# Moving expert-weight conversions between stages, and scaling the last two tiles on ScalarE

### Which function is being tuned?

```python
p_d = softmax(q1 k1) - lam * softmax(q2 k2)          # group A: 4 heads, differential, rotary, chunk mask
p_f = softmax(q k / 8 + cum_logf[t] - cum_logf[s])   # group B: 8 heads, forgetting attention, causal
x   = x + concat(A, B) @ w_out
hm  = rmsnorm(x, norm_ffn_g)                         # x * rsqrt(mean(x^2) + eps) * g, then the router picks experts
for e in range(16):
    a = silu(hm @ w_gate[e]) * (hm @ w_up[e])        # w_gate, w_up: 1024 x 512; w_down: 512 x 1024
    y = y + combine[:, e] * (a @ w_down[e])
out = rmsnorm(x + y, norm_final_g)
```

### What was edited?

It moves transfers of `turn_weights` to other stages: 44 in the sweep (24 before), 84 in the differential attention (64), 64 in the projections (44) and none in the forgetting attention (60). In the projections the wait before transfer k becomes that for key product k // 2 + 1. The last two of the 16 norms have the scaling of their halves on ScalarE (`scaled`), behind all its other work of the stage, and only the multiplication by the gains on GpSimd. The loads of the projection weights (`fetch_wf`) keep their places relative to the attention, every 7th transfer in place of every 5th.

```diff
--- before.py
+++ after.py
@@ -641,7 +641,8 @@
                                     e.wait_ge(moved, 2 * k - 2)
                                 e.tensor_tensor(out=rot[k % 2][0][:], in0=tAc, in1=tBs, op=ALU.subtract).then_inc(roped, 1)
                                 e.tensor_tensor(out=rot[k % 2][1][:], in0=tBc, in1=tAs, op=ALU.add).then_inc(roped, 1)
-                                turn_weights(e, k)
+                                for i in range(44 * k // NJOB, 44 * (k + 1) // NJOB):
+                                    turn_weights(e, i)
 
                         @block.tensor
                         def _(e):
@@ -792,14 +793,14 @@
                                 e.dma_start(out=w[:, c, :], in_=w_cols(w_in[:, col:col + 512])[:, c, :]).then_inc(wf_in[k // 4], 16)
 
 
+                            for k in range(84):
+                                e.wait_ge(s["powered"], NS * k // 84 + 1)
+                                turn_weights(e, 44 + k)
+                                if k % 7 == 2:
+                                    fetch_wf(k // 7)
                             for k in range(64):
-                                e.wait_ge(s["powered"], NS * k // 64 + 1)
-                                turn_weights(e, 24 + k)
-                                if k % 5 == 2 and k < 60:
-                                    fetch_wf(k // 5)
-                            for k in range(44):
-                                e.wait_ge(k_done, 32 * k // 44 + 1)
-                                turn_weights(e, 88 + k)
+                                e.wait_ge(k_done, k // 2 + 1)
+                                turn_weights(e, 128 + k)
 
                         @block.scalar
                         def _(e):
@@ -1228,7 +1229,8 @@
                                     half = slice(512 * hf, 512 * hf + 512)
                                     if hf:
                                         e.wait_ge(hmb_ok, 2 * p + 1)
-                                    e.tensor_scalar(out=hmf[:], in0=x2t[tk][:, half], scalar1=ssc[:, tk:tk + 1], scalar2=None, op0=ALU.mult).then_inc(hmf_ok, 1)
+                                    if p < 14:
+                                        e.tensor_scalar(out=hmf[:], in0=x2t[tk][:, half], scalar1=ssc[:, tk:tk + 1], scalar2=None, op0=ALU.mult).then_inc(hmf_ok, 1)
                                     e.wait_ge(hmf_ok, 2 * p + hf + 1)
                                     e.tensor_tensor(out=hmb[:, half], in0=hmf[:], in1=gbf[:, half], op=ALU.mult).then_inc(hmb_ok, 1)
 
@@ -1242,10 +1244,6 @@
                                 e.dma_start(out=wo[:, c, :], in_=w_out[:, c, :]).then_inc(wo_in, 16)
                             normed = 0
                             for g in range(52, NS):
-                                for k in range(60):
-                                    if 52 + (NS - 52) * k // 60 == g:
-                                        e.wait_ge(s["powered"], g + 1)
-                                        turn_weights(e, 132 + k)
                                 for i in range(1, 4):
                                     if g == end_of(i):
                                         e.wait_ge(s["scored"], g)
@@ -1294,6 +1292,14 @@
                                 e.wait_ge(logged2, p + 1)
                                 e.activation(out=ssc[:, tk:tk + 1], in_=ssc[:, tk:tk + 1], func=AF.Exp, scale=-0.5).then_inc(rooted, 1)
 
+                            def scaled(p):
+                                tk = tile_at(p)
+                                e.wait_ge(rooted, p + 1)
+                                for hf in range(2):
+                                    e.wait_ge(hmb_ok, 2 * p + hf)
+                                    e.activation(out=hmf[:], in_=x2t[tk][:, 512 * hf:512 * hf + 512], func=AF.Copy,
+                                                 scale=ssc[:, tk:tk + 1]).then_inc(hmf_ok, 1)
+
                             for kind, n, _ in order["ACT"]:
                                 if kind == "exp":
                                     power(n)
@@ -1301,6 +1307,8 @@
                                     square(n)
                                 else:
                                     root(n)
+                            scaled(14)
+                            scaled(15)
 
                         @block.vector
                         def _(e):
```

### What did one profiled run look like?

The page is one execution under the profiler, slowest core; times in us unless marked ns, Lnnn a source line. Parts: engine busy times, 40 slices in busy tenths (PEclk is TensorE's granted clock), DMA queues, the critical chain, the costliest instruction groups (busy, mean ns, idle before and its releaser), DMA issues. The chain is left out here.

```text
span 1420.9 us, 31976 instructions; the slowest of 8 cores (1386.9 to 1420.9 us)
## 1 busy us (share of the span) xinstructions
PE 1172.3 (83%) x11239; PEld 656.0 (46%) x11239; DVE 720.2 (51%) x1604; ACT 757.0 (53%) x1034; POOL 437.2 (31%) x500
## 2 busy tenths in 40 slices
PE   0799998999999999998998989888549899998300
PEld 0344453665666654444554444444324355566200
DVE  2466663365555664113454466787643233332288
ACT  2244443999999962225998899973111122121132
POOL 0144434111111111111114143544653355555210
PEclk9999998999999999999999999989759999999755
DMA  9665553566656567777579765773154679999597
GB/s 191 135 140 136 125 129 52 71 81 76 78 75 81 79 79 97 85 84 123 124 114 135 133 110 90 127 142 88 40 186 165 245 240 307 288 306 302 188 317 323
DMA packets 75678, 209.16 MB, mean 147 GB/s; under 512 B 12539, under 2 KB 19579, under 8 KB 67328
## 3 DMA queue, kind: packets, MB, share of 16 engines
q0 software_dynamic: 55936, 153.14, 54.0%
q1 hardware_dynamic: 19584, 53.92, 12.8%
HBM read 240.85 MB, written 84.41 MB: 229 GB/s over the span
## 5 line engine op out<-in xcount | busy, mean ns | idle before, releaser
L1278 ACT ACTIVATE s_PTf<-pair 128x1024 bf16<-128x1024 f32 (+1 forms) x288 | 269.9, 1002 | 33.8 <-PE pair L379 21.6
L360 ACT ACTIVATE s_PT<-pair 128x1024 bf16<-128x1024 f32 (+1 forms) x288 | 261.5, 1034 | 7.6 <-PE pair L379 7.2
L379 PE MATMUL pair<-s_QT,s_KT 64*128 64x256 bf16 (+1 forms) x2304 | 229.2, 275 | 23.1 <-ACT s_PTf L1278 11.4
L953 PE MATMUL bank<-s_V,s_PT 128*128 128x129 bf16 x2240 | 178.2, 222 | 7.1 <-DVE s_PT L370 5.7
L953 PEld LDWEIGHTS bank<-s_V,s_PT 128*128 128x128 bf16 x2240 | 128.6, 98 | 66.8 <-issue 66.6
L1537 PE MATMUL bank<-s_Vp,s_PTf 128*128 128x65 bf16 x2240 | 123.7, 199 | 12.4 <-issue 5.7
L379 PEld LDWEIGHTS pair<-s_QT,s_KT 64*128 64x128 bf16 x2304 | 75.5, 94 | 124.4 <-issue 90.4
L1537 PEld LDWEIGHTS bank<-s_Vp,s_PTf 128*128 128x128 bf16 x2240 | 89.1, 100 | 74.7 <-issue 74.4
L325 PE MATMUL bank<-s_Oflat,s_hT 128*128 128x512 bf16 x512 | 121.5, 381 | 0.0
L1321 DVE TENSOR_TENSOR s_Vp<-s_V,s_eb 128x1040 bf16<-128x1040 bf16 (+1 forms) x80 | 95.3, 1227 | 2.3 <-PEq L776 2.1
L325 PE MATMUL bank<-s_wdb,s_aT 128*128 128x512 bf16 (+3 forms) x368 | 86.8, 388 | 9.9 <-DVE s_wo L1909 2.6
(11 more groups left out here) (294 smaller groups left out, 1940.6 us busy)
## 6 DMA issues: line engine op xcount, KB each, us to landing
s_Oflat<-xb SPq DMA_DIRECT2D x36, 512.0 KB, 5.0
wg_scratch<-wg POOLq DMA_DIRECT2D x64, 256.0 KB, 5.8
wu_scratch<-wu POOLq DMA_DIRECT2D x64, 256.0 KB, 5.5
wd_scratch<-wd POOLq DMA_DIRECT2D x64, 256.0 KB, 5.4
s_xT<-xT SPq DMA_DIRECT2D x16, 512.0 KB, 5.8
out<-s_xgT SPq DMA_DIRECT2D x16, 512.0 KB, 9.9
hm_scratch<-s_hmb SPq DMA_DIRECT2D x16, 256.0 KB, 2.6
s_wdb<-ys_scratch POOLq DMA_DIRECT2D x4, 1024.0 KB, 23.9
```

Source lines behind the costliest of these rows:

```text
L360: e.activation(out=PT[:, g % RING, :].rearrange("p (z n) -> p z n", z=2)[:, :, 0:n], in_=pairs[g % 2][:, :].rearrange("p (z n) -> p z n", ...
L379: mm = e.matmul(out=banks[2 * (g % 2) + z][:, k * 256:(k + 1) * 256 - q0], lhsT=KT[64 * z:64 * z + 64, kb // 8, st["d"], (kb % 8) * 128:(k ...
L953: mm = e.matmul(out=banks[4 + 2 * (u % 2) + z][:, q * 129:(q + 1) * 129], lhsT=PT[:, g % RING, at0:at0 + 128], rhs=V[:, st["kb"] + k, st[" ...
L1278: e.activation(out=PT[:, g % RINGF, :].rearrange("p (z n) -> p z n", z=2)[:, :, 0:n], in_=pairs[g % 2][:, :].rearrange("p (z n) -> p z n", ...
```

### How long did it take before?

| | |
|---|---|
| time, median of 3 runs (lowest, highest) | 1460.14 us (1419.5, 1498.99) |
| the profiled execution's own time | 1422.46 us |
| its span, slowest of 8 cores | 1420.9 us (the cores: 1386.9 to 1420.9) |
| TensorE matmuls, busy | 1172.3 us (83%) |
| ScalarE, busy | 757.0 us (53%) |
| VectorE, busy | 720.2 us (51%) |
| GpSimd, busy | 437.2 us (31%) |

### What happened to the run time?

Change in run time: +0.92%.

| | before | after |
|---|---|---|
| time, median (lowest, highest), 4 runs each | 1439.82 us (1417.77, 1498.99) | 1443.09 us (1430.85, 1520.58) |
| the profiled execution's own time, its span | 1422.46, 1420.9 us | 1432.47, 1430.8 us |
| the middle one of the 8 cores' spans | 1398.7 us | 1414.5 us |

The changed kernel is slower: the ratio to the time before is 1.0092, with a 95% interval of 1.0048 to 1.0135. Runs slowed by a disturbed die are left out of the ratio but not of the medians, which therefore lie closer together than the kernels are.

The account below looks back on a forecast made before the run. Little that moves was held to lie on the path setting the end, with exponentials bounding the forgetting attention; +5 +3 -4 -2 gave +2 us on a profiled 1422.5 us, and the time was put at 1434 us, between 1406 and 1470.

Parts of the forecast that it names:

- strongest way to slower: Projections into forgetting attention: larger backlog, wot load 20 us late, sweep starves 10 us, 1452 us; slower by over 2%: 0.14.
- The projections keep their own length: Projections, 540 to 655 us: TensorE is busy all 115 us, so their length stays despite 64 conversions instead of 44.
- An overload of about 10 us by their end, and 5 us of waiting for wot: Projections: 64 conversions make DMA 1.09 of the time, about 10 us over; TensorE then waits 5 us more for wot.
- The forgetting attention gains 4 us, as only its traffic slowed it: Forgetting attention, 720 to 965 us: exponentials bound it, its 60 conversions are not awaited; removing their traffic gives 4 us.
- The sweep loses 3 us, the differential attention nothing: Sweep: 20 more conversions, DMA to about 0.89, x loads later, 3 us; differential attention waits for no transfer, 0.
- The end gains 1 to 2 us: Before the token gather: earlier norms hide behind VectorE's index table; fewer collisions of the two engines give 1 to 2 us.
- The "0": Differential attention: it waits for no transfer, so the added conversions cost 0 us there.

### Why the prediction of no change was wrong

The main cause of the slowdown is the load of wot, the transposed output weights, which TensorE reads between its attention steps early in the forgetting attention. It stands in GpSimd's queue behind the weight conversions of the projections, and with 64 of them in place of 44 it lands so late that the stretch from the first exponential of that stage to the first read of wot grows from 23.5 to 42.9 us (middle of 8 cores). With the 20 extra conversions left out of the changed kernel it is 23.0 us; with them added to the kernel before it is 44.2 us.

The prediction put +2 us; the kernel is 0.9% slower (1.0092, interval 1.0048 to 1.0135) and the middle core's span is 15.8 us longer. The prediction named the mechanism and mis-sized it. As the strongest way to slower it named a larger backlog with wot 20 us late, and a sweep that starves for 10 us: the first half is what happened (19.4 us), the second is not. Point by point, with the stages measured up to the first gather of tokens:

- **The projections keep their own length.** Right: 143.8 us before and after, at a DMA share of 1.04 between 540 and 655 us.
- **An overload of about 10 us by their end, and 5 us of waiting for wot.** This is the step that failed. The price of a conversion was about right, 2.3 us of all DMA engines (86 us for 9.8 MB before; afterwards, with the engines never free, the same 115 us moved 110 GB/s, which is 12.7 MB or 48 conversions, one per 2.4 us). The overload was taken as the average of one stretch, 1.09 x 115 us, and cut off where that stretch ended. But the queue had been over its rate ever since the stage began. On core 1 the 64 conversions were issued between 524 and 661 us, one per 2.1 us, and at one per 2.4 us they need 153 us, an estimate of 17 us too much for these 136 us; the first 24 came in two bursts, faster still. A conversion took 12 to 16 us to land around 580 us, 19 to 24 us around 630 us and up to 29 us at the end. The new pacing also issues eight of them in the last 13 us before the load of wot, which is 19 us of transfers. The eight pieces of wot landed after 36.6 us in the median, against 16.6 us. TensorE then waited 12.6 to 20.4 us in one piece (0.4 to 3.3 us before), not 5 us more, and waits for the loads of transposed x, in the same stretch, cost 2 to 4 us more. Measured: +19.4 us for a forecast of +5.
- **The forgetting attention gains 4 us, as only its traffic slowed it.** The direction was right and the size low: 289.0 to 281.6 us from the first read of wot on, -7.4 us. With its 60 conversions left out and nothing else changed, the kernel before took 281.2 us there, so this is the price of that traffic and no recovery from the long wait. (A kernel with all 60 and only the scaling moved to ScalarE took 286.5 us, so the price is 5 to 8 us.) The prediction said that TensorE waits for none of these transfers, which is true, but idle time of TensorE for which the profile shows no cause and that it calls issue (3 to 9 us a core before, 0 after), and a stretch at half clock behind the one stop that was followed up, went with the transfers. Of 21 such stops of over 0.8 us on the eight cores before, 20 ended 1.1 to 1.8 us after the end of a block of TensorE's own instructions on its DMA queue.
- **The sweep loses 3 us, the differential attention nothing.** Measured +1.5 us for the sweep, which is no more than it differs between kernels that leave it alone (243.0 to 244.7 us), and +2.7 us for the differential attention, whose waits for issue went from 0 to 2.2 us a core to 0.2 to 5.7 us as its DMA share rose from 0.64 to 0.82 (core 1). The changed kernel without the 20 extra conversions of the projections has the same load in the differential attention (a DMA share of 0.78 to 0.81) and took +1.1 us there, with 0.2 to 1.8 us of issue, so between 1 and 3 us can be put down to the load. The "0" missed the same kind of cost that the forgetting attention was relieved of.
- **The end gains 1 to 2 us.** It gained 0.6 us (71.5 to 70.9 us from the last exponential to the first gather), with the ScalarE scaling alone as well; but with the scaling and without 20 conversions it took 71.6 us, so no gain is shown. The reading that VectorE's index table and not the norms ends that stretch was right.

The sum: +1.5 +2.7 +19.4 -7.4 -0.6 is +15.6 us; the first gather of the middle core moved from 1039.9 to 1053.7 us, +13.8 us, and the middle span by +15.8 us. The forecast was +2. Of the slowest core only +9.9 us is seen, in the profiled runs, since before it was a core (3) that took 377.5 us from the first gather to the end where the middle was 356.5, and after one (1) that took 370.3.

"DMA: Bandwidth & Descriptors" of the Trainium skill, section "Two DMAs through the same engine are not ordered", says that within one queue of a DMA engine descriptors start in order. By that rule a late load waits for what stands ahead of it in its own queue, and the traces agree in so far as wot on GpSimd's queue came to take 20 us more to land (16.6 to 36.6 us) and the loads of transposed x issued by SyncE in the same stretch, 640 to 710 us, 8 us more (8.7 to 16.6 us). That these were slowed too says that the engines which both queues share were full; how much of wot's delay is order in its queue, no run separates.

### What carries over to other kernels?

Before transfers that nobody awaits are moved into a stage where "the DMA engines have room", add up the whole queue over the whole stage, not the average of its steadiest part, and ask what load is issued next on that queue and which engine meets it in its fixed order: a backlog costs nothing in the stage that builds it and is paid by the first awaited load behind it. Compare the rate of issue inside a burst, and not only its mean, with the rate at which the queue drains. The growth of the issue-to-landing time of like transfers through a stage shows such a backlog directly. Background traffic also has a price where nothing waits for it by name; look for idle time put down to issue, and for the clock behind it.

### What did the runs show of the hardware that was not expected?

- With float32-to-bf16 conversions in DRAM at a DMA share of 0.68 to 0.76, TensorE stood still between instructions for 3.1 to 8.7 us a core in 245 us. With them left out, at a share of 0.17 to 0.18, it was 0 to 0.8 us, and with 40 conversions at 0.54 to 0.57 it was 0.4 to 3.4 us. TensorE went on 1.1 to 1.8 us after the end of a 16.4 KB instruction packet in 20 of 21 such stops of over 0.8 us.
- One such stop of 3.16 us was followed by a granted clock of 0.50 between 774 and 780 us, and four attention multiplications took 0.61 us for 0.39. The exponentials on ScalarE kept their own length of 1.02 us but came one in 2.1 us, for one in 1.0 before the stop: they waited for TensorE.
- With hardly anything but such conversions the DMA engines moved 110 GB/s of bf16 written at a share of 1.04, against 292 GB/s at a share of 0.88 in the expert stage (1200 to 1415 us, before), where nothing is converted: a share near 1 says nothing of the bytes.
